# Attention values placed behind all projection groups of a slot, in front of the next scores

## The edit

The values of batch `s - 1` are issued behind all items of slot `s` and no longer behind its first; the scores of slot `s + 1` follow them directly, except in the four slots with gates. The programs of the other engines are as they were. Slots with one item keep their order.

```diff
         for s in range(NB):
             scores(s)
-            for it in SLOT_ITEMS[s][:1]:
+            for it in SLOT_ITEMS[s]:
                 item(it)
             if s:
                 values(s - 1)
-            for it in SLOT_ITEMS[s][1:]:
-                item(it)
             if s in GATE_AFTER:
```

## The computation

```python
h = modulate(rmsnorm(x, norm1_g[l]), sh1, sc1)
xr, gr, q, k, v = jnp.split(h @ w_in[l], splits, axis=-1)
y_rnn = rg_lru_group(xr, gr, ...)          # convolution, gates, scan
# attention: chunks of 64 queries, each with its own and the 8 chunks before as keys
s = jnp.einsum('bnqhd,bnkhd->bnhqk', q, kb) * scale + bias
p = jax.nn.softmax(s, axis=-1)
y_att = jnp.einsum('bnhqk,bnkhd->bnqhd', p, vb)
x = x + g1[:, None, :] * (jnp.concatenate([y_rnn, y_att], axis=-1) @ w_out[l])
# then: rmsnorm, modulate, w_up, convolution over time, silu(ug) * uv, w_down, final rmsnorm
```

## Where the time went without the edit

| | |
|---|---|
| median of 3 runs | 918.47 us |
| the profiled execution | 916.62 us, span 915.1 us on the slowest core |
| TensorE busy over the span | 783.2 us (86%) |
| VectorE, ScalarE, GpSimd busy | 538.5, 402.8, 277.9 us |
| 170 to 300 us: TensorE busy, granted clock | 107.19 of 130 us, 0.90 |
| 300 to 430 us: TensorE busy, granted clock | 112.37 of 130 us, 0.92 |
| idle before the value matmuls (L636), ended by the bias product on VectorE | 29.8 us in 12 waits |
| the same, ended by the normalisation on VectorE | 14.7 us in 4 waits |

### Its profile

The page is one execution under the profiler, slowest core; times in us unless marked ns, Lnnn a source line. Parts: engine busy times, 40 slices in busy tenths (PEclk is TensorE's granted clock), DMA queues, the critical chain, the costliest instruction groups (busy, mean ns, idle before and its releaser), DMA issues.

```text
span 915.1 us, 12578 instructions; the slowest of 8 cores (911.0 to 915.1 us)
## 1 busy us (share of the span) xinstructions
PE 783.2 (86%) x4113; PEld 345.0 (38%) x4192; DVE 538.5 (59%) x705; ACT 402.8 (44%) x517; POOL 277.9 (30%) x286
## 2 busy tenths in 40 slices
PE   0176697698589789789799999999999999999994
PEld 0032243243233334234344444444444444444442
DVE  0043858827643764956678888888887861223224
ACT  2123376278348638425754554544554541111111
POOL 3015503513600414653155445445434330000000
PEclk9999799799789979989899999999999999999998
DMA  9999500412251553559145544333221160033433
GB/s 166 183 210 243 89 1 3 115 24 47 51 157 24 88 121 65 161 163 229 52 70 81 72 67 65 62 47 47 35 34 27 21 184 1 12 104 103 104 93 138
DMA packets 34911, 81.46 MB, mean 89 GB/s; under 512 B 3872, under 2 KB 4000, under 8 KB 33056
## 3 DMA queue, kind: packets, MB, share of 16 engines
q0 software_dynamic: 14112, 37.49, 26.0%
q1 hardware_dynamic: 20736, 43.15, 15.9%
HBM read 101.34 MB, written 16.78 MB: 129 GB/s over the span
## 4 chain that ended last, share of the span: by engine, by line
PE 72%; DVE 10%; DMA 8%; ACT 4%; issue 4%; SPq 1%; POOL 1%; DVEq 0%; ACTq 0%; POOLq 0%
PE psum L698 32%; PE psum L715 17%; PE psum L577 8%; PE psum L596 5%; DMA xt<-x_in 4%; DMA tb<-tbias 3%; DVE acc L999 2%; PE psum L636 2%; PE psum L582 2%; DVE xt L954 2%; PE psum L617 2%; PE psum L638 1%; DMA mods<-ada_w 1%; DVE xcb L1004 1%; DVE t_B L1054 1%
## 5 line engine op out<-in xcount | busy, mean ns | idle before, releaser
L698 PE MATMUL psum<-h,uring 128*128 128x512 bf16 x1380 | 304.7, 381 | 7.8 <-DVE cacc L1106 6.1
L698 PEld LDWEIGHTS psum<-h,uring 128*128 128x128 bf16 x1408 | 138.2, 98 | 174.0 <-issue 9.3
L715 PE MATMUL psum<-gbuf,wdn 128*128 128x512 bf16 x690 | 156.1, 379 | 0.7
L1102 DVE SCALAR_TENSOR_TENSOR cacc<-psum,prm,cacc 128x1023 f32<-128x1023 f32 x88 | 112.8, 1282 | 52.3 <-ACT cacc L882 52.0
L554 POOL TENSOR_TENSOR gbuf<-cacc,cacc 128x1024 bf16<-128x1024 f32 x44 | 103.8, 2358 | 118.8 <-DVE cacc L1106 74.1
L882 ACT ACTIVATE cacc<-psum,prm 128x1024 f32<-128x1024 f32 x88 | 105.8, 1202 | 73.2 <-PE psum L698 73.2
L1106 DVE SCALAR_TENSOR_TENSOR cacc<-psum,prm,cacc 128x1022 f32<-128x1022 f32 x88 | 112.5, 1279 | 4.6
L715 PEld LDWEIGHTS psum<-gbuf,wdn 128*128 128x128 bf16 x704 | 68.9, 98 | 83.1
L1119 DVE SCALAR_TENSOR_TENSOR xd<-psum,prm,xd 128x512 f32<-128x512 f32 x32 | 24.0, 751 | 116.6 <-PE psum L715 112.4
L831 ACT ACTIVATE pb<-psum 128x2048 bf16<-128x2048 f32 (+3 forms) x48 | 59.1, 1232 | 64.2 <-PE psum L617 64.2
L898 ACT ACTIVATE sq<-xd 128x512 bf16<-128x512 f32 x32 | 20.2, 630 | 132.6 <-DVE xd L1119 132.6
(11 more groups left out here) (111 smaller groups left out, 923.4 us busy)
## 6 DMA issues: line engine op xcount, KB each, us to landing
mods<-ada_w POOLq DMA_DIRECT2D x24, 512.0 KB, 16.0
uring<-w_up POOLq DMA_DIRECT2D x44, 256.0 KB, 4.6
x2r<-x_in SPq DMA_DIRECT2D x32, 256.0 KB, 5.7
x_mem<-x2r SPq DMA_DIRECT2D x32, 256.0 KB, 4.9
xd<-x_mem SPq DMA_DIRECT2D x32, 256.0 KB, 4.5
out<-xd SPq DMA_DIRECT2D x32, 256.0 KB, 2.4
xt<-x_in SPq DMA_DIRECT2D x6, 1024.0 KB, 16.7
wdn<-w_down POOLq DMA_DIRECT2D x22, 256.0 KB, 5.7
```

The source lines that it names most:

```text
L698: ins = h.matmul(bank(b0 + t % 2), uring[k % NU][:, kc, :], h2[t][:, kc, :], start=kc == 0, stop=kc == 7)
L715: ins = h.matmul(bank(DOWN_BANK[n % 4]), wdn[kc][:, m * 128:(m + 1) * 128], gbuf[kc][:, tok(t)], start=kc == 0, stop=kc == NFC - 1)
L1102: h.scalar_tensor_tensor(ca[:, 1:1024], pu[:, 0:1023], w1, ca[:, 1:1024], ALU.mult, ALU.add).then_inc(SEM["conv2"], 1)
```

## Measured

The edit cost 1.8% of the run time.

The median rose from 917.87 to 934.11 us; the ratio is 1.0182, with a 95% interval of 1.0161 to 1.0204. The profiled execution took 933.78 us, with a span of 932.2 us against 915.1. One of the four executions took 1051.38 us, with a granted clock of 0.81 to 0.83 on four of its cores; ratios here leave such slow executions out, and medians keep them.

A forecast was written before the change was run, and what follows sets the result against it. TensorE was taken to set the pace in the attention stages, in order and stopping for VectorE and ScalarE. Terms 2.7 + 3 + 1.7 + 1.7 - 3.5 = 5.6 us, about 4.5 kept, gave 923 us, range 917.5 to 929.

The forecast's parts named there:

- the stretch up to slot 8: Loss 1, slots 6 and 7: values end later, so the projection needing vt's bank stands still about 2.7 us.
- the chain ends with a second projection: Loss 2, slots 12, 16, 28, 32: chain ends 1.9 us later, bank and kt waits grow, about 0.8 us each, 3 in all.
- a steadier clock: Part of the case for the other side: TensorE's clock, granted 0.90 and 0.92 in these stages, steadies and comes out in full.
- the other side: Slots 9 and 10 swallow the delayed normalisation, slot 12's filled wait and clock count fully: about 915.5 us; faster by over 0.3%: 0.13.
- Slot 25: Loss 3: the modulation waits 1.40 us for its weights, with 1.7 us of values now behind it instead of ahead.
- Slot 52: Loss 4: VectorE is the backlog; its normalisation, which started without a wait, would stand some 1.7 us.
- The gain in slot 12: The second projection fills the values' 2.99 us wait for the bias product, gaining 2 to 2.8 us.
- two further gains of 0.5 us: Slots 23 and 28 were each claimed to give 0.5 us.
- a part of the loss, about 1 us, would fall into waits that are there anyway: Of the 5.6 us summed loss about 4.5 was kept, since part falls into existing waits.
- The waits of slots 9 and 10: In the case for the other side, at about 915.5 us, these waits swallow the delayed normalisation.

## Looking back

### Why the prediction had the direction right and the size wrong

**The main cause.** In a slot that follows the end of a head pair's chain, the denominator (ScalarE) and the normalisation (VectorE) wait for the last value matmuls, and both engines work in the order of their programs, in which the emptying of PSUM banks and the recurrence steps stand behind those two operations. Moving the values behind the last group made ScalarE's idle time before the 16 denominators rise from 19.8 to 42.4 us and VectorE's before the 16 normalisations from 6.9 to 20.3 us. TensorE then waited for banks that nobody emptied. The changed kernel took 934.11 us (1.0182 of before). With the values put back in those slots alone it took 919.51 us (1.0031); with the values left at their new place, but ScalarE and VectorE emptying before the denominator and the normalisation, it took 916.24 us (1.0000). With these two orders and the values at their old place it took 917.74 us (1.0015), so once nothing that frees a bank stands behind the two operations, the place of the values no longer costs time. The Trainium skill, "PSUM — Partial Sum Buffer", section on engine and sequencer instructions, calls the queues of ScalarE and VectorE strict FIFO; the trace agrees, with a v group that was ready during a 4.17 us wait and was emptied 0.6 us after it.

**Direction: right, and the mechanism was named.** The prediction said that the denominator and the normalisation hang on the moved values and stand ahead of the emptying. That holds, but it forecast 923 us (917.5 to 929), and 934.11 was measured: 16 us lost where it had 4.5. The terms that were too small are those for the stretch up to slot 8 (2.7 us against 7.1) and for the chain ends with a second projection (3 against 6.1), and slots 0 to 3 (2.1 us), slot 5 and slot 49, which it did not look at, stood at nothing.

**The wait in slot 7 for the copy of a v group (vt) out of its bank: right to 0.1 us, but only part of that stretch.** The prediction took 2.27 us for the chain and 0.68 for the copy and expected about 2.7 us of standing still. The wait was 2.74 us. But between the starts of slots 3 and 8 the kernel lost 7.1 us (4.9 to 8.3 by core), for two reasons that the sum did not have:

- Slot 5. The values that end a chain, now last in slot 4, made k wait there too: 0.9 us for a k group that VectorE had not emptied, 1.6 us for one that ScalarE, held up behind the denominator, had not emptied. Slot 6 began 2.4 us later. The prediction costed ScalarE's queue in slots 12, 16, 28 and 32 only, and as a share of 0.8 us.
- The clock. Behind such waits TensorE ran at a lower clock on some cores. On the slowest core, the 16 projection matmuls of slot 6 took 5.31 us and the 16 of slot 7 took 5.25; with both engines emptying first each took 3.63. That is 1.7 + 1.6 = 3.3 us for work that the change did not touch. The prediction spoke of a steadier clock only as a chance for the other side. Over slots 3 to 55, the length of the stretch times what the granted clock lacks of 1 rose from 22.0 to 26.2 us on the median core. By this estimate the clock has at most about 4 of the 14 us lost there, since part of that lack falls into idle time.

**Waits of 0.8 us each for the moved chains of slots 12, 16, 28 and 32: 3 us forecast, 6.1 measured** (the starts of the slots' scores moved by 0.5 us from slot 13 to 17, 3.5 from 17 to 19, 0.7 from 26 to 33 and 1.4 from 33 to 35, medians of the cores). In slot 18 the wait for kt, a k group that ScalarE has to empty, grew from 1.27 to 1.98 us, and the 8 matmuls behind it took 3.03 us, where 8 took 1.9 before. This is ScalarE's queue again: with ScalarE's order alone changed, slots 17 to 19 lost 0.5 us, with VectorE's alone 3.2.

**Slot 25: right in kind.** A modulation that waits for its weights now stands ahead of the values. 1.7 us were forecast, for the values behind the wait, and the median step to slot 26 was 2.7, between -1.5 and +4.8 by core. On the slowest core 1.85 us more lay between the modulation and the next scores, for the values, and the weights came 0.81 us later, counted from the slot's own scores. With the old order in that slot alone the median step was 0.0, and the kernel took 931.23 us; the gain in time is within the intervals.

**Slot 52: 1.7 us forecast, 2.9 measured for slots 45 to 55.** The largest step in that stretch was not at slot 52 but at slot 49 (1.2 us), right behind slot 48, in which the values that end another chain moved behind a second group and which the sum did not have; from slot 52 to 53 the kernel gained 0.3 us and from 53 to 55 it lost 1.1. With the values put back in the slots that follow the end of a chain, the stretch lost nothing (-0.1).

**The gain in slot 12: right in kind, and somewhat larger.** 2 to 2.8 us were forecast for filling the 2.99 us wait, and 3.4 came. Of the two further gains of 0.5 us, the one in slot 23 came (0.5) and the one in slot 28 did not (0.0); slots 19 to 25 together gave 0.3.

**That a part of the loss, about 1 us, would fall into waits that are there anyway: wrong.** The waits of slots 9 and 10 moved along with the rest, since VectorE, which ends them, was later by the same amount. Slots 8 to 12 changed by 0.4 us, and at slot 55 the median core was 14.1 us late.

**What stays open.** ScalarE's edit moved both its recurrence steps and its emptying ahead of the denominator; which of the two counts more was not tried apart. The two edits of order are not free either: on the kernel before they gave 1.0015, with losses up to slot 12 and a gain in slots 41 to 45. Both orders together took the waits away and brought this gain at once, and why ScalarE's order gives it was not looked into. Neither was the loss of 2.1 us in slots 0 to 3, which both orders left at 1.9 and the old place behind the chain ends took to -0.1.

### What to carry to other kernels

An operation that waits for a late producer should stand behind the work that frees buffers, on every engine that has such an operation: moving a producer later in one program means reading the programs of its consumers, and what stands behind them. Mend all the engines together: here VectorE's edit alone gave 1.4 of 18.2 thousandths, which is within the noise, and ScalarE's alone 9.9, and the wait in slot 7 went over to the other engine or grew. Price a new wait of TensorE with the slower matmuls that may follow it, not with the wait alone.

### What the runs showed of the hardware that was not expected

TensorE's granted clock fell in stretches in which it was busy all the time, soon after short waits. Windows of the changed kernel on its slowest core (stretch, length, busy us of PE, PEld, DVE, ACT and POOL, granted clock, DMA share, GB/s):

```profile
138.00:140.90 2.90, 1.68 (x28) 0.96 (x28) 0.80 (x4) 1.46 (x3) 0.00 (x0) 1.00 0.02 6
141.00:146.20 5.20, 5.20 (x18) 1.97 (x17) 1.36 (x3) 1.73 (x2) 0.00 (x0) 0.67 0.00 0
148.80:151.50 2.70, 0.02 (x2) 0.00 (x0) 1.38 (x3) 2.52 (x4) 0.00 (x0) 1.00 0.00 0
151.56:156.80 5.24, 5.24 (x22) 2.09 (x23) 4.77 (x7) 3.02 (x6) 0.00 (x0) 0.68 0.01 3
```

A mean of 0.67 is a mix of its two levels, 2.4 and 1.2 GHz. TensorE had stood still twice, for 0.9 and 1.6 us, ahead of the first drop, and for 2.7 us ahead of the second. The same program on core 5 of the same execution stood 2.74 us at the same place and kept its clock:

```profile
138.93 3.63 PE L582 MATMUL psum<-w_v,xn 128*128 128x512 bf16 x16
...
147.74 3.61 PE L582 MATMUL psum<-w_v,xn 128*128 128x512 bf16 x16 [2.74 <-DVE vt L986]
```

So the same wait cost 2.7 us on one core and 2.7 + 1.6 us on another. All eight cores stood 2.74 us there, and on five of them the matmuls behind took about 5 us or more. Where the wait was 3.49 us, with ScalarE's order alone, they took 4.9 to 6.5 us on all eight; without the wait, with both orders, 3.6 us on all eight. The Trainium skill, "TensorE: Matmul & The Clock Gate", section on what is actually happening, says that a clock gate sets the rate by how busy the engine has been recently; the lower clock behind the waits agrees with it, but the length of the last wait alone did not decide it, as the two cores show.
